# Summing the second adaLN product and spreading its rows in f32r halves, the sum in two jobs

**Profiler page.** How to read it: one execution, slowest core, us unless ns; L and a number is a source line. 1 busy time by engine, 2 the same in 40 slices (tenths; PEclk the granted TensorE clock), 3 DMA queues, 4 the chain that set the end, 5 groups by cost and what they waited for, 6 DMA issues and landing times.

```text
span 646.1 us, 7183 instructions; the slowest of 8 cores (631.7 to 646.1 us)
## 1 busy us (share of the span) xinstructions
PE 580.9 (90%) x2722; PEld 468.9 (73%) x2722; DVE 414.1 (64%) x485; ACT 322.1 (50%) x421; POOL 78.3 (12%) x91
## 2 busy tenths in 40 slices
PE   0737899998999979969999999999999997999995
PEld 0636688766887758854888888888888666778884
DVE  0588867787777866457565455114654767978985
ACT  3945533553444454312556433123564457878883
POOL 0299200000000001121110110001102000000000
PEclk9966699998999999998999999999999986999999
DMA  7998457669776874683663456005644996999980
GB/s 215 293 251 263 110 153 198 162 176 254 212 186 183 202 222 131 186 201 104 196 196 113 121 158 195 1 0 163 196 109 123 304 361 192 306 309 313 318 302 33
DMA packets 78994, 124.56 MB, mean 193 GB/s; under 512 B 6244, under 2 KB 37220, under 8 KB 78832
## 3 DMA queue, kind: packets, MB, share of 16 engines
q1 hardware_dynamic: 73488, 106.05, 55.8%
q0 software_dynamic: 5024, 17.89, 9.7%
q10 hardware_dynamic: 448, 0.16, 0.1%
HBM read 123.53 MB, written 0.56 MB: 192 GB/s over the span
## 4 chain that ended last, share of the span: by engine, by line
PE 55%; DMA 6%; DVE 5%; issue 2%; ACT 2%; DVEq 0%; ACTq 0%
PE ps L589 17%; PE ps L590 17%; PE ps L591 17%; DMA b_ada<-in_ada_w 4%; DVE b_acc L1138 2%; PE ps L684 2%; DMA b_raw<-in_w_in 2%; PE ps L825 1%; PE ps L768 1%; ACT b_parts L891 1%; DVE b_parts L1039 1%; DVE b_yr L1222 0%; DVE b_v L1039 0%; ACT b_sq_r L969 0%; DVE b_x L1036 0%
## 5 line engine op out<-in xcount | busy, mean ns | idle before, releaser
L1039 DVE TENSOR_TENSOR b_parts<-b_raw,b_parts 128x1024 fp32r<-128x1024 f32 (+1 forms) x102 | 121.8, 1218 | 31.6 <-ACT b_parts L891 30.9
L891 ACT ACTIVATE b_parts<-b_raw 128x1024 fp32r<-128x1024 f32 (+1 forms) x102 | 103.1, 1036 | 59.2 <-DMA b_raw<-in_w_in 30.4
L589 PE MATMUL ps<-b_hT,b_parts 128*128 128x512 f32 (+1 forms) x208 | 85.0, 409 | 0.0
L590 PE MATMUL ps<-b_hT,b_parts 128*128 128x512 f32 (+1 forms) x208 | 83.4, 401 | 0.0
L591 PE MATMUL ps<-b_hT,b_parts 128*128 128x512 f32 (+1 forms) x208 | 83.3, 400 | 0.0
L589 PE MATMUL ps<-b_parts,b_hT 128*128 128x512 f32 x200 | 78.7, 394 | 4.6 <-DVE b_parts L1039 4.5
L590 PE MATMUL ps<-b_parts,b_hT 128*128 128x512 f32 x200 | 77.9, 389 | 0.0
L591 PE MATMUL ps<-b_parts,b_hT 128*128 128x512 f32 x200 | 77.9, 389 | 0.0
L1039 DVE TENSOR_TENSOR b_parts<-b_raw_tail,b_parts 128x1024 fp32r<-128x1024 f32 x53 | 63.2, 1222 | 9.6 <-ACT b_parts L891 7.7
L891 ACT ACTIVATE b_parts<-b_raw_tail 128x1024 fp32r<-128x1024 f32 x53 | 54.7, 1057 | 10.8 <-PE ps L591 10.7
L1138 DVE SCALAR_TENSOR_TENSOR b_acc<-b_ada,b_small,b_acc 128x1024 f32<-128x1024 f32 x28 | 35.6, 1279 | 20.8 <-DMA b_ada<-in_ada_w 20.8
(11 more groups left out here) (217 smaller groups left out, 1142.4 us busy)
## 6 DMA issues: line engine op xcount, KB each, us to landing
b_raw<-in_w_in SPq DMA_DIRECT2D x56, 512.0 KB, 5.3
b_ada<-in_ada_w POOLq DMA_DIRECT2D x32, 512.0 KB, 5.8
b_raw_tail<-in_w_up SPq DMA_DIRECT2D x17, 512.0 KB, 10.9
b_ada<-in_ada_w SPq DMA_DIRECT2D x8, 1024.0 KB, 15.3
b_raw_tail<-in_w_gate SPq DMA_DIRECT2D x15, 512.0 KB, 12.0
b_raw_tail<-in_w_down SPq DMA_DIRECT2D x14, 512.0 KB, 13.2
b_raw_early<-in_w_in SPq DMA_DIRECT2D x8, 512.0 KB, 6.9
b_raw<-negf_rows SPq DMA_DIRECT2D x8, 512.0 KB, 5.8
```

Source lines behind the costliest of these rows:

```text
L589: pe.matmul(o, sh, mh, start=start, stop=False, **kw)
L590: pe.matmul(o, sh, ml, start=False, stop=False, **kw)
L891: act.activation(parts[:, m % SPLIT, 0, 0:size], raw_at(n)[:, 0:size], ACT.Copy).then_inc(hi_made, 1)
L1039: return dve.tensor_tensor(o, value, f(hi), ALU.subtract)
```

**Starting point.**

| what | value |
|---|---|
| median of 3 runs (lowest, highest) | 649.73 us (647.42, 651.31) |
| profiled execution: its time; span of its slowest core | 648.36 us; 646.1 us |
| spans of its eight cores | 631.7 to 646.1 us |
| TensorE matmul, VectorE, ScalarE busy | 90%, 64%, 50% of the span |
| L891 ScalarE, high half of a 128x1024 piece, mean | 1,036 ns |
| L1039 VectorE, low half of a 128x1024 piece, mean | 1,218 ns |
| L575 POOL, 128x1024 add, mean | 2,390 ns |
| L768, `ada`: instructions, median matmul | 16, 592 ns |
| L825, `row`: instructions, median matmul | 20, 587 ns |
| 285 to 301 us: TensorE busy, granted clock | 8.74 us, 0.79 |
| 517 to 540 us: TensorE busy, granted clock | 18.92 us, 0.80 |
| 590 to 615 us: TensorE busy, granted clock, DMA share | 25.00 us, 1.00, 1.01 |
| 615 to 646 us: TensorE busy, granted clock, DMA share | 24.13 us, 0.97, 0.46 |

**Reference program.**

```python
mod = silu(c) @ ada_w + ada_b                       # 1024 x 6144
sh1, sc1, g1, sh2, sc2, g2 = split(mod, 6)
h = modulate(rms_norm(x, norm1_w), sh1, sc1)
rq, rk, rv, rg, fq, fk, fv, ff, gr, gf = split(h @ w_in)
y_ret = silu(rg) * head_norm(retention(rotary(rq), rotary(rk), rv))
y_fox = forgetting_attention(fq, fk, fv, log_sigmoid(ff + b_f))
merged = sigmoid(gr) * (y_ret @ ret_proj) + sigmoid(gf) * (y_fox @ fox_proj)
x = x + g1 * (merged @ w_out)
h2 = modulate(rms_norm(x, norm2_w), sh2, sc2)
x = x + g2 * ((silu(h2 @ w_gate) * (h2 @ w_up)) @ w_down)
out = rms_norm(x, norm_f_w)
```

**Change tried.** The sum and the row spreading use f32r halves. `acc2` is split row by row (`adapart`): ScalarE makes the high half in one of two buffers, VectorE the low half in place. Job `ada` 0 sums rows 0 and 1, job `ada` 1 rows 2 and 3 into the same two banks, with the second queries (`fq`, 1) between them; the transposes of `yr` come behind. `mod5` is scaled behind the last transposes of probabilities, split by ScalarE (high) and POOL (low), and POOL builds the selectors `one_of`. `row` 3 now stands behind `row` 0, and `row` 4 behind `row` 1.

```diff
@@ -85,20 +85,18 @@
     for d in range(1, KT):
         jobs += [("mix", d), ("ro", d - 1)]
     jobs += [("fq", 0), ("ro", KT - 1), ("v", 0), ("kA", 0), ("turn_fq", 0), ("kB", 0), ("ada", 0),
-             ("turn_yr", 0), ("turn_yr", 1), ("fq", 1), ("s", 0)]
+             ("fq", 1), ("ada", 1), ("turn_yr", 0), ("turn_yr", 1), ("s", 0)]
     beside = [[("turn_fq", 1), ("gr", 0)], [("gr", 1)], [("rp", 0)], [("rp", 1), ("v", 1)], [("gf", 0)], [("gf", 1)], []]
     for h in range(FH - 1):
         jobs += [("kA", h + 1), ("pt", h), ("kB", h + 1), ("pv", h), ("s", h + 1)] + beside[h]
     jobs += [("fpA", 0), ("pt", FH - 1), ("fpA", 1), ("pv", FH - 1), ("fpB", 0), ("fpB", 1), ("row", 2), ("turn_m", 0),
-             ("row", 0), ("woA", 0), ("turn_m", 1), ("woA", 1), ("woB", 0), ("woB", 1), ("row", 1),
+             ("row", 0), ("row", 3), ("woA", 0), ("turn_m", 1), ("woA", 1), ("woB", 0), ("woB", 1), ("row", 1), ("row", 4),
              ("turn_h2", 0), ("turn_h2", 1)]
     n = len(FF_CHUNKS)
     for j in range(n):
         jobs += [("gate", j), ("up", j)]
         if j > 0:
             jobs += [("turn_f", j - 1)]
-        if j in (1, 2):
-            jobs += [("row", 2 + j)]
     for i in range(FT):
         if i == DOWN_EACH // 2:
             jobs += [("turn_f", n - 1)]
@@ -106,6 +104,7 @@
     return jobs
+ROWS_BEHIND = ("pt", FH - 1)
 ADA2, ADA2_EARLY = 4 * KT, 16
 FP_FIRST = 6
 DOWN_EACH = FT // 2
@@ -119,6 +118,8 @@
 def ring_outs(job):
     if job[0] == "down":
         return int(job[1] % DOWN_EACH == DOWN_EACH - 1)
+    if job == ("ada", 0):
+        return 0
     return RING_OUTS.get(job[0], 0)
@@ -223,6 +224,10 @@
         for i in range(ADA2_EARLY, ADA2):
             at = self.steps.index(("take", ("v", 0), (i - ADA2_EARLY) // 2)) + 1
             self.steps.insert(at + (i - ADA2_EARLY) % 2, ("ada2", i, 0))
+        at = self.steps.index(("ada2", ADA2 - 1, 0)) + 1
+        self.steps[at:at] = [("adapart", 0, 0), ("adapart", 1, 0)]
+        at = self.steps.index(("take", ("kB", 0), 0)) + 1
+        self.steps[at:at] = [("adapart", 2, 0), ("adapart", 3, 0)]
         self.loads = []
         for step in self.steps:
@@ -290,7 +295,7 @@
         ones_r = at(216.5, "ones_r", [P, P], F32R)
         rope_own = at(220, "rope_own", [P, 2, P])
         small = at(221, "small", [P, 232])
-        pick = at(221.94, "pick", [P, 4, 4])
+        pick = at(221.94, "pick", [P, 4, 4], F32R)
         cact, adab, nw1 = small[:, 0:8], small[:, 8:56], small[:, 56:64]
         modT, amul = small[:, 64:80], small[:, 80:88]
         mean, root, rstd = small[:, 88:97], small[:, 97:106], small[:, 106:115]
@@ -308,6 +313,8 @@
         ada1 = [at(kb, f"ada1{q}", [P, KT, 2, QW]) for q, kb in enumerate((96, 112, 184, 200))]
         acc2 = at(128, "acc2", [P, 4 * D])
+        acc2_lo = at(128, "acc2_lo", [P, 4 * D], F32R)
+        acc2_hi = at(204, "acc2_hi", [P, 2, D], F32R)
         rqT = at(144, "rqT", [P, 2, RH * P], F32R)
         rq_m = at(148, "rq_m", [P, 2, HALF])
         aT = at(148, "aT", [P, 2, TT, RH, P], F32R)
@@ -345,6 +352,8 @@
         h2T = at(48, "h2T", [P, 2, KT, P], F32R)
         sc2, sh2 = (at(56 + 4 * i, n, [P, D]) for i, n in enumerate(("sc2", "sh2")))
         nw5 = at(64, "nw5", [5, D])
+        rows_hi, rows_lo = at(68, "rows_hi", [5, D], F32R), at(144, "rows_lo", [5, D], F32R)
+        one_of = at(184, "one_of", [5, 5, P], F32R)
         sq, x2, y, g2, nf, x1, h2 = (at(148 + 4 * i, n, [P, D]) for i, n in
                                      enumerate(("sq", "x2", "y", "g2", "nf", "x1", "h2")))
         sg = at(180, "sg", [P, 2, HALF])
@@ -376,6 +385,8 @@
             sem(n) for n in ("xt_turned", "xnT_made", "acc1_step", "acc1p_step", "mod_summed", "mod_made", "amul_made"))
         h_mod, h_last, h_hi, h_lo = sem("h_mod"), sem("h_last"), sem("h_hi"), sem("h_lo")
         acc2_step, s_mod4 = sem("acc2_step"), sem("s_mod4")
+        acc2_hi_made, acc2_lo_made, ada_used = sem("acc2_hi_made"), sem("acc2_lo_made"), sem("ada_used")
+        rows_scaled, rows_hi_made, one_of_made = sem("rows_scaled"), sem("rows_hi_made"), sem("one_of_made")
         rq_made, rk_swapped, rk_part, rk_made = (
             sem(n) for n in ("rq_made", "rk_swapped", "rk_part", "rk_made"))
@@ -580,6 +591,10 @@
             pool.memset(nw5[:, :], 1.0).then_inc(nw_ones, 1)
             pool.wait_ge(nw_ones, 1)
             pool.dma_start(nw5[2:3, :], norm2_w).then_inc(s_nw2, 16)
+            pool.wait_ge(pair_done, plan.pair["s", FH - 1] + 1)
+            pool.tensor_copy(one_of[:, :, :], ident[0:5, 0:5].unsqueeze(2).to_broadcast([5, 5, P])).then_inc(one_of_made, 1)
+            pool.wait_ge(rows_hi_made, 1)
+            pool.tensor_tensor(rows_lo[:, :], mod5[:, :], f(rows_hi[:, :]), ALU.subtract).then_inc(rows_made, 1)
         @block.tensor
@@ -760,13 +775,20 @@
                     own_chunk(job, yrT)
                 elif kind == "ada":
-                    pe.wait_ge(acc2_step, ADA2)
-                    for q in range(2):
-                        ring_wait(r + q)
-                        for i in range(4):
-                            c = slice(i * D + q * HALF, i * D + (q + 1) * HALF)
-                            last = pe.matmul(ring_bank(job, q)[0:4, :], pick[:, i, :], acc2[:, c], start=(i == 0), stop=(i == 3))
-                        last.then_inc(ring_done, 1)
+                    out_job = ("ada", 1)
+                    for i in (2 * j, 2 * j + 1):
+                        pe.wait_ge(acc2_lo_made, i + 1)
+                        for q in range(2):
+                            if i == 0:
+                                ring_wait(plan.ring[out_job] + q)
+                            c, bank = slice(q * HALF, (q + 1) * HALF), ring_bank(out_job, q)[0:4, :]
+                            pe.matmul(bank, pick[:, i, :], acc2_hi[:, i % 2, c], start=(i == 0), stop=False)
+                            last = pe.matmul(bank, pick[:, i, :], acc2_lo[:, i * D + q * HALF:i * D + (q + 1) * HALF],
+                                             start=False, stop=(i == 3))
+                            if i == 3:
+                                last.then_inc(ring_done, 1)
+                        if i < 2:
+                            last.then_inc(ada_used, 1)
                 elif kind == "ff":
                     pe.wait_ge(*piece_ready(m))
@@ -819,11 +841,13 @@
                     pe.wait_ge(h2_made, j + 1)
                     turned(job, 0, turn_of(job, 0)[0])
                 elif kind == "row":
+                    pe.wait_ge(one_of_made, 1)
                     pe.wait_ge(rows_made, 1)
                     for q in range(2):
                         ring_wait(r + q)
-                        pe.matmul(ring_bank(job, q), ident[0:5, j:j + 1].to_broadcast([5, P]), mod5[:, q * HALF:(q + 1) * HALF],
-                                  start=True, stop=True).then_inc(ring_done, 1)
+                        row, c = one_of[:, j, :], slice(q * HALF, (q + 1) * HALF)
+                        pe.matmul(ring_bank(job, q), row, rows_hi[:, c], start=True, stop=False)
+                        pe.matmul(ring_bank(job, q), row, rows_lo[:, c], start=False, stop=True).then_inc(ring_done, 1)
                 elif kind in ("gate", "up"):
                     own_chunk(job, h2T)
                 elif kind == "turn_f":
@@ -910,6 +934,14 @@
             for step in steps[1:]:
                 if step[0] == "ada2":
+                    continue
+                if step[0] == "adapart":
+
+                    i = step[1]
+                    act.wait_ge(acc2_step, ADA2)
+                    if i >= 2:
+                        act.wait_ge(ada_used, i - 1)
+                    act.activation(acc2_hi[:, i % 2, :], acc2[:, i * D:(i + 1) * D], ACT.Copy).then_inc(acc2_hi_made, 1)
                     continue
                 if step[0] == "split":
                     hi_part(step[1])
@@ -990,6 +1022,9 @@
                     if len(hi.shape) == 3:
                         bank = bank.rearrange("p (b t) -> p b t", t=P)
                     act.activation(hi, bank, ACT.Copy).then_inc(take_hi, 1)
+                    if job == ROWS_BEHIND and i == 1:
+                        act.wait_ge(rows_scaled, 1)
+                        act.activation(rows_hi[:, :], mod5[:, :], ACT.Copy).then_inc(rows_hi_made, 1)
                 elif kind == "ff":
                     bank, free = ring_ready(job)
                     act.activation(ff_z[:, cols], bank[0:FH, :], ACT.Identity, bias=bf).then_inc(free, 1)
@@ -1138,6 +1173,13 @@
                         dve.scalar_tensor_tensor(out=o, in0=a, scalar=cact[:, k:k + 1], in1=o, op0=ALU.mult,
                                                  op1=ALU.add).then_inc(acc2_step, 1)
                     continue
+                if step[0] == "adapart":
+
+                    i = step[1]
+                    c = slice(i * D, (i + 1) * D)
+                    dve.wait_ge(acc2_hi_made, i + 1)
```

(15 more changed lines are left out.)

**After the run.** Slower: a run takes 0.98% more time than it did.

The changed kernel took 656.55 us as the median of its runs, the one before 649.73 us; the ratio is 1.0098 (95% interval 1.0068 to 1.0128), which is about 6.4 us more. The forecast was 645.9 us. The profiled execution took 657.71 us, its slowest core's span is 655.6 us.

The account below looks back on a forecast made before the run. TensorE was taken to bound both changed places, though at the sum it first waits for data. Sum 0 us, projection start 0 us, rows 3 and 4 -3.8 us: 649.7 - 3.8 = 645.9 us, range 643.0 to 649.5 us.

Parts of the forecast that it names:

- The sum: 0 us, within 1.5 us: At the sum of acc2: about 5 us less matmul time, nearly all lost to later halves and low clock; 0 us net.
- the first low half: In the sum, VectorE's first low half of acc2 was put at about 1.2 us, like the second.
- The projection's start stays where it was: 0 us: At the output projection: its bank is row 0's, copied out only at about 517.3 us, so the start stays; 0 us.
- row 4, put behind row 1: Around the output projection: row 4 falls into TensorE's wait for the second norm.
- Rows 3 and 4: 3.8 us, sure and kept: In the channel layer: both rows leave TensorE's chain, 1.91 us each; -3.8 us, kept since weights arrive some microseconds ahead.
- The way to a time that is not shorter: Waits before sum and at output projection, low clock after: about 4 us, 650 us; within 0.5%: 0.37, slower: 0.08.

**Why the prediction was wrong.**

The main cause of the slowdown: the change put low halves (VectorE's subtraction of a value's f32r high half from it) beside a POOL instruction at two places where TensorE waits for the result, and the prediction had no term for that. A low half of 128x1024 elements took about 2.55 us there and 1.22 us alone. In the sum the stretch from the last acc2 step to the first scores rose from 15.1 to 17.2 us, and was 15.6 us with POOL's mask addition held back. From the first fox_proj matmul to the last matmul of the kernel the time rose from 142.2 to 144.9 us (medians of the cores), and was 140.1 us in a run in which only POOL's subtraction of the rows was held until the last attention output was split.

In parts: from the first fox_proj matmul to the first gate matmul the changed kernel took 46.9 us for 42.4. Ahead of row 2 it lost 3.1 us, since a low half on VectorE waits there for POOL and stands behind the new high half; at the start of the output projection it lost another 1.8 us, since row 3 now stands ahead of it and the clock is low. Gate and up became 3.6 us shorter, but 2.4 us of that came back as a wait in the down product. With the stall and without the move of rows 3 and 4 the time from the first fox_proj matmul to the last matmul was 141.8 us, with the move and without the stall 139.2 us; between 141.1 and 142.2 us was measured with the old rows.

By the whole time, the change alone had a ratio to the kernel before of 1.0098 (1.0068 to 1.0128). With POOL's mask addition held and the rows split one weight piece later it was 0.9965 (0.9918 to 1.0012), wholly below that. With the new sum alone it was 1.0012 (0.9958 to 1.0066), and with only rows 3 and 4 put back between the chunks 0.9987 (0.9889 to 1.0085), which overlaps the changed kernel's. With POOL's subtraction alone held back it was 1.0083 (0.9951 to 1.0215), which shows nothing either way, so for that remedy only the stretches speak.

- *The sum: 0 us, within 1.5 us.* It cost 2.1 us. The form was right: the halves begin only when acc2 is complete, the sum's second bank waits for the keys, and the second queries start at a low clock. The term that was mis-sized is the first low half, put at 1.2 us; it took 2.55 us in the median, because POOL adds the attention mask at that moment. With POOL held until the low halves are made it took 1.2 us, and the stretch cost only 0.5 us more than before. That is within the forecast's 1.5 us.

- *Why VectorE waits.* In the traces the low half that starts behind a POOL addition or subtraction ends 1.1 us after POOL ends: POOL's subtraction of the rows ran from 513.44 to 515.80 us, and VectorE's low half, begun at 514.34 us, ended at 516.89 us. The Trainium skill, SBUF — State Buffer, section Who interferes with whom, says that a VectorE instruction with two inputs in SBUF contends with a GpSimd instruction that reads SBUF, and that whichever issues first holds the shared pair until it is done. The trace agrees: 2.55 us behind POOL, 1.22 us when POOL was held back. A low half with one operand in PSUM took 0.29 us beside POOL's subtraction, no longer than elsewhere. The price could have been read before: in the kernel before, the low half of a weight piece begun at 292.74 us, behind POOL's addition from 292.16 to 294.50 us, took 2.84 us.

- *Ahead of row 2: no term at all.* The prediction took row 2's start as given; this is the step that failed most. From the first fox_proj matmul to row 2 it took 18.0 us for 14.9. ScalarE makes the rows' high half ahead of a weight piece, VectorE's low half of that piece then meets POOL's subtraction, and the last attention output's low half stands behind both. TensorE idles 2.0 us, and the clock falls to 0.50, which makes up the other 1.1 us. Holding POOL's subtraction alone brought 15.9 us, of which about 0.3 us was a wait for that subtraction, and splitting the rows one piece later 14.9 us: at least 2.1 us come from the collision, about 0.7 us from the order alone.

- *The projection's start stays where it was: 0 us.* This step failed too. The mechanism was read correctly (row 3 forces the projection onto row 0's bank, which ScalarE copies out behind three splits), but it was tied to a time read off the trace, and it hangs on the merge. Everything in it moved with the late merge, and the start itself came 5.2 us behind the first merge transpose, 3.4 us before; with the stall gone and row 3 still ahead it was 4.7 us. With rows 3 and 4 back between the chunks, and all else as changed, it was 2.1 us. That row 4, put behind row 1, would cost nothing was right: from the projection's start to the first gate matmul it took 21.7 us, 22.0 before.

- *Rows 3 and 4: 3.8 us, sure and kept.* Gate and up did become 3.6 us shorter (69.0 to 65.4 us). They were not kept: the down product took 33.2 us for 30.7. ScalarE waited 6.0 us there for weights to land, lost its lead, and TensorE then waited up to 2.6 us for a split piece (both on the slowest core). The forecast had the weights some microseconds ahead, and that was too little. Putting the two rows back cost 2.5 us there, gave 2.4 us back in the down product and 3.1 us in all from the first fox_proj matmul to the last. So in the changed kernel the move was a loss. With the stall ahead of row 2 gone and the move kept, that stretch was 139.2 us, 3.0 us below the kernel before and 1.9 us below the run with the new sum and the old rows: half or more of the forecast 3.8 us is there once nothing ahead of it stalls, though part of the wait in the down product remains (32.2 us).

- *The way to a time that is not shorter* was named rightly in kind, longer waits with a low clock behind them, but placed before the sum and at the output projection and priced at 4 us, with an end at 650 us. The wait that cost most behind fox_proj's start stood in neither place but ahead of row 2, and the end was 656.55 us.

What stays open: the stretches make about 4.8 us (2.1 and 2.7), the whole times 6.4 us. Two of the changed kernel's cores, among them the slowest, also waited 3.6 and 6.4 us for weights between the first and the second scores (19.4 and 22.1 us for 15.8 us); on the slowest core of that execution this is the largest single loss. No core of the kernel before waited there, but one of the eight did, for 4.5 us, in the run with the old sum and the new rows, whose program the change does not touch up to that place. With the new sum 8 of the 48 cores waited over 2 us. So it isn't shown that the change causes this, and it isn't excluded that it makes it more frequent. Nor is it shown why, in the one execution with the rows part alone, the wait for weights in the down product was only 0.5 us in the median, so that the stretch from the first fox_proj matmul took 142.1 us there, no more than before; how much of the saving comes back as that wait is not settled.

**What to carry to other kernels.**

Before a split or a copy is put into an idle slot, see what the third engine does at that moment: a subtraction of two SBUF operands on VectorE was twice as long behind a POOL instruction as alone (2.55 and 1.22 us). The mean in the table of the kernel before (1,218 ns) did not show it; a single row of its trace (2.84 us) did. A start that hangs on a chain is predicted from that chain's own start, not from a time read off the clock. Matmuls taken off a stage that TensorE bounds are worth their time only as far as the next supply, here the weights, is ahead by that much.

**What was not expected of the hardware.**

- A low half of 128x1024 took 1.22 us alone, and 2.45 to 3.24 us at the two places of the changed kernel where POOL had started first, on all eight cores; the end came 1.1 us behind POOL's. Where VectorE's low half had begun 0.2 us ahead, it took 1.23 us, and POOL's addition 3.22 us instead of 2.34.
- Work on 5 partitions took as long as on 128: the rows' high half 1.06 us (a weight piece 1.04 us), POOL's subtraction 2.36 us (its mask addition 2.34 us).
- TensorE's granted clock on the slowest core was 0.50, the 1.2 GHz level, in 520 to 528 us, after 24 narrow matmuls, three wide ones and 2.00 us of idle time; with 0.66 us of idle time at the same place it was still 1.00 until 521 us of that run.
